# Moving the row sums of the modulation products from TensorE to VectorE in a two-block transformer kernel

### Which function is being tuned?

```python
mod = jax.nn.silu(c) @ w_ada[li] + b_ada[li]                       # w_ada: 1024 x 6144
sh1, sc1, gt1, sh2, sc2, gt2 = jnp.split(mod[:, None, :], N_MOD, axis=-1)
mc = jnp.split(jax.nn.silu(c_ctx) @ w_ada[li] + b_ada[li], N_MOD, axis=-1)
h_lat = modulate(layer_norm(x), sh1, sc1)
h_ctx = modulate(layer_norm(ctx), mc[0], mc[1])                    # only mc[0], mc[1] are used
```

### Which lines change?

Job ("ada", i) is gone, and with it the 32-column `csil`, the copy of its bank by ScalarE, and the constant `groupsum`. In its place VectorE forms the weighted sum over the eight row blocks itself, reading the weight unit in the ring: for a unit a and a vector v (two for a = 0 to 3, one for the others) it does one `tensor_scalar` and seven `scalar_tensor_tensor` on 128 x 512 tiles, each with one column of `csil` as its scalar. This is a piece, and there are sixteen. What is left in the row tile is, for every column, 128 partial sums, one in each partition. The adac job turns this tile by transposes and VectorE sums over the 128. In a piece each instruction needs the result of the one before, and waits for it by a semaphore (`link`).

Two tables set where this is done. `ADA_ROWS_BEHIND` says behind which job VectorE does a piece (if another engine empties that job, VectorE does the piece when it comes to that place in the list), and `ADA_SUM_BEHIND` behind which job the adac job stands. The adac jobs of units 6 and 8 are gone: those of 7 and 9 turn two rows at once. `adarow` has four rows instead of two. The weight unit of an ada is now released by VectorE (`ada_read`), and no more by TensorE. Independently of that, the third token tile is turned ahead of job cqkv 1, and the job fmeta stands behind fv 2 instead of fv 3.

```diff
+ADA_SUM_BEHIND = {("fv", 0): 0, ("fv", 2): 1, ("fgate", 0): 2, ("fgate", 3): 3, ("kr", 0): 4, ("fq", 1): 5, ("fk", 0): 7,
+                  ("mgate", 0): 9, ("mgate", 2): 10, ("mgate", 3): 11}
+ADA_ROWS_BEHIND = {("cqkv", 1): (0, 0), ("cqkv", 2): (0, 1), ("cmeta", 0): (1, 0), ("fv", 0): (1, 1), ("fv", 1): (2, 0),
+                   ("fv", 2): (2, 1), ("flog", 0): (3, 0), ("fgate", 0): (3, 1), ("fgate", 1): (4, 0), ("kr", 0): (5, 0),
...
@@ last_read
-                last = (name, j) if name == "ada" else ("cmeta", 0) if name == "cqkv" else ("fmeta", 0) if name == "fv" else (name, 3)
+                if name == "ada":
+                    return sem("ada_read"), max(n for n, piece in enumerate(ADA_ROWS_ORDER) if piece[0] == j) + 1
@@ job_matmuls
-            elif name == "ada":
-                pe.wait_ge(sem("csil_ready"), 1)
-                u = unit(FIRST_OF_UNIT[(name, i)])
-                for k in range(2):
-                    for gp in range(4):
-                        mm = pe.matmul(bank(A, 0, 512, (32 * gp, 32 * gp + 32)), csil[:, 2 * gp + k, :],
-                                       u[:, 2 * gp + k, :], start=(k == 0), stop=(k == 1))
             elif name == "adac":
-                pe.wait_ge(sem("ada_rows"), i + 1)
-                row = T("adarow", i % 2 * 512, 512)
+                pe.wait_ge(sem("ada_read"), max(n for n, piece in enumerate(ADA_ROWS_ORDER) if piece[0] == i) + 1)
                 if i in PERM:
-                    pe.wait_ge(sem("const_loaded"), 16)
-                    lo = i % 2 * 64
+                    both = T("adarow", ada_row(i - 1, 0), 2 * 512).rearrange("p (m k) -> p k m", k=KT)
                     for k in range(KT):
-                        mm = pe.matmul(bank(A, 2 * k, 2, (lo, lo + 64)),
-                                       row.rearrange("p (m k) -> p k m", k=KT)[:, k, :], C("groupsum"),
-                                       start=True, stop=True)
+                        mm = pe.transpose(bank(A + k // 4, k % 4 * P, P), both[:, k, :], ident)
                     return mm
-                for m in range(4):
-                    mm = pe.transpose(bank(A, m * P, P), row[:, m * P:m * P + P], ident)
+                for v in range(ada_vectors(i)):
+                    for m in range(4):
+                        mm = pe.transpose(bank(A + v, m * P, P), T("adarow", ada_row(i, v) + m * P, P), ident)
@@ job_empty
-                sums = ada_sum[:, i % 2]
-                e.tensor_reduce(sums, bank(A).rearrange("p (c g r) -> p c r g", c=4, g=4)[:, :, 0:2, :], AX, ALU.add)\
+                n = 8 if i in PERM else 4 * ada_vectors(i)
+                sums = ada_sum[:, i % 2, 0:n]
+                e.tensor_reduce(sums, PS[:, A * BANK:A * BANK + n * P].rearrange("p (c t) -> p c t", t=P), AX, ALU.add)\
                     .then_inc(sem("ada_summed"), 1)
@@ tiles_in
                 if (name, i) == ("cqkv", 1):
                     turn_x(1, 6)
-                if (name, i) == ("ada", 0):
-                    turn_x(2, 6)
+                    turn_x(2, 4)
@@ vector engine
+            def ada_rows(name, i):
+                if (name, i) not in ADA_ROWS_BEHIND:
+                    return
+                a, v = ADA_ROWS_BEHIND[name, i]
+                u = unit(UNIT_AT[("ada", a)])
...
+                row = T("adarow", ada_row(a, v), 512)
+                ins = dve.tensor_scalar(row, u[:, 0, :], csil[:, 0, v:v + 1], None, ALU.mult)
+                for k in range(1, KT):
+                    link(ins)
+                    ins = dve.scalar_tensor_tensor(out=row, in0=u[:, k, :], scalar=csil[:, k, v:v + 1], in1=row,
+                                                   op0=ALU.mult, op1=ALU.add)
+                ins.then_inc(sem("ada_read"), 1)
```

More of the change, by code:

```diff
@@ L140 @@
 JOBS = []
-_ada = 0
-for _name, _n, _engines in (("cqkv", 4, "d"), ("cmeta", 1, "d"), ("fv", 4, "da"), ("fmeta", 1, "d"), ("flog", 1, "d"),
-                            ("fgate", 4, "a"), ("cq", 2, "d"), ("ckv", 1, "d"), ("kr", 1, "d"), ("fq", 4, "da"), ("fk", 4, "da"), ("mgate", 4, "a")):
-    for _i in range(_n):
-        JOBS.append((PROJ1, _name, _i, _engines[_i % len(_engines)]))
-        if _n == 4 and _i % 2:
-            if _ada:
-                JOBS.append((PROJ1, "adac", _ada - 1, "d"))
-            JOBS.append((PROJ1, "ada", _ada, "a"))
-            _ada += 1
-JOBS.append((PROJ1, "adac", 11, "d"))
-assert _ada == 12
+ADA_SUM_BEHIND = {("fv", 0): 0, ("fv", 2): 1, ("fgate", 0): 2, ("fgate", 3): 3, ("kr", 0): 4, ("fq", 1): 5, ("fk", 0): 7,
+                  ("mgate", 0): 9, ("mgate", 2): 10, ("mgate", 3): 11}
+ADA_ROWS_BEHIND = {("cqkv", 1): (0, 0), ("cqkv", 2): (0, 1), ("cmeta", 0): (1, 0), ("fv", 0): (1, 1), ("fv", 1): (2, 0),
+                   ("fv", 2): (2, 1), ("flog", 0): (3, 0), ("fgate", 0): (3, 1), ("fgate", 1): (4, 0), ("kr", 0): (5, 0),
+                   ("fq", 0): (6, 0), ("fq", 1): (7, 0), ("fk", 0): (8, 0), ("fk", 1): (9, 0), ("mgate", 0): (10, 0),
+                   ("mgate", 1): (11, 0)}
+ADA_ROWS_ORDER = list(ADA_ROWS_BEHIND.values())
+for _name, _first, _n, _engines in (("cqkv", 0, 4, "d"), ("cmeta", 0, 1, "d"), ("fv", 0, 3, "da"), ("fmeta", 0, 1, "d"),
+                                    ("fv", 3, 4, "da"), ("flog", 0, 1, "d"), ("fgate", 0, 4, "a"), ("cq", 0, 2, "d"),
+                                    ("ckv", 0, 1, "d"), ("kr", 0, 1, "d"), ("fq", 0, 4, "da"), ("fk", 0, 4, "da"),
+                                    ("mgate", 0, 4, "a")):
+    for _i in range(_first, _n):
+        JOBS.append((PROJ1, _name, _i, _engines[_i % len(_engines)]))
+        if (_name, _i) in ADA_SUM_BEHIND:
+            JOBS.append((PROJ1, "adac", ADA_SUM_BEHIND[_name, _i], "d"))
 PROJ1_UNITS = []
-for _ph, _name, _i, _ in JOBS:
-    if _name == "ada" or (_name not in ("adac", "cmeta", "fmeta", "flog", "cq", "ckv", "kr") and _i == 0):
-        PROJ1_UNITS.append((_name, _i))
+for _i, _name in enumerate(("cqkv", "fv", "fgate", "fq", "fk", "mgate")):
+    PROJ1_UNITS += [(_name, 0), ("ada", 2 * _i), ("ada", 2 * _i + 1)]
 U_UP = len(PROJ1_UNITS)
@@ L414, in last_read @@
                 name, j = PROJ1_UNITS[i]
[L415 removed]
+                if name == "ada":
+                    return sem("ada_read"), max(n for n, piece in enumerate(ADA_ROWS_ORDER) if piece[0] == j) + 1
+                last = ("cmeta", 0) if name == "cqkv" else (name, 3)
                 return sem("job_done"), [n for n, a in enumerate(JOBS) if a[1:3] == last][0] + 1
@@ L706, in job_matmuls @@
             elif name == "flog":
-                pe.wait_ge(sem("slot_dve"), emptied([n for n, j in enumerate(JOBS) if j[1] == "fmeta"][0])[1])
+                pe.wait_ge(sem("slot_dve"), emptied([n for n, j in enumerate(JOBS) if j[1] == "cmeta"][0])[1])
                 for t in range(4):
@@ L892, in job_empty, with jobs_empty @@
             return copy(raw[:, i % 2, 259:771], bank(A))
-        def jobs_empty(e, which, phase, after=None):
+        def jobs_empty(e, which, phase, after=None, behind=None):
             for n, (ph, name, i, eng) in enumerate(JOBS):
-                if ph != phase or eng != which:
+                if ph != phase:
+                    continue
+                if eng != which:
+                    if behind:
+                        behind(name, i)
                     continue
@@ L2078, in _ @@
             dve.memset(T("small"), 1.0).then_inc(stage("small_clear"), 1)
-            dve.memset(T("csil"), 0.0).then_inc(stage("csil_clear"), 1)
             def scaled_x(t):
@@ L2136, in rope @@
                 return dve.tensor_tensor(o2, t[2], t[3], ALU.add)
+            def ada_rows(name, i):
[3 more added lines that the diff above has]
+                u = unit(UNIT_AT[("ada", a)])
+                if (a, v) == (0, 0):
+                    dve.wait_ge(sem("csil_ready"), 1)
+                if v == 0:
+                    dve.wait_ge(*loaded(UNIT_AT[("ada", a)]))
+                held = next((b for b in range(a - 1, -1, -1) for q in range(ada_vectors(b))
+                             if ada_row(b, q) == ada_row(a, v)), None)
+                if held is not None:
+                    reader = next(b for b in sorted(ADA_SUM_BEHIND.values()) if b >= held)
+                    dve.wait_ge(sem("job_done"), 1 + [n for n, j in enumerate(JOBS) if j[1:3] == ("adac", reader)][0])
+                row = T("adarow", ada_row(a, v), 512)
[5 more added lines that the diff above has]
+                ins.then_inc(sem("ada_read"), 1)
             def forget_sums(name, i):
                 if name == "cqkv" and i < 2:
-                    xT_half(2 + i, 6 if i == 0 else 0)
+                    xT_half(2 + i, 4 if i == 0 else 0)
                 if (name, i) == ("fv", 2):
```

49 lines of the change are left out of this document (22 added, 27 removed).

### What did one profiled run look like?

One profiled execution on the slowest core, in us unless ns is written; L12 is line 12 of the kernel. 1 busy time (PEld: TensorE's weight loads), 2 busy tenths in 40 slices (PEclk: granted clock), 3 DMA queues, 4 the chain that ended last, 5 costly groups with the idle time before them and its releaser, 6 DMA issues.

```text
span 1601.0 us, 32249 instructions
## 1 busy us (share of the span) xinstructions
PE 1455.7 (91%) x14257; PEld 829.8 (52%) x14257; DVE 663.6 (41%) x1306; ACT 411.0 (26%) x914; POOL 205.0 (13%) x220
## 2 busy tenths in 40 slices
PE   7999999899999998978899997892999988988986
PEld 4445757575554554757788885352333322323322
DVE  3111015454404926756666675276122222222224
ACT  3120125452200005645454553011100000000002
POOL 1200000310001111013333444020000000000000
PEclk9999999999999997989999999895999999999998
DMA  7455530410421111000000000805899999999992
GB/s 277 158 192 203 191 130 2 139 38 14 146 72 60 53 53 53 2 2 4 4 4 4 5 4 2 336 20 219 351 428 427 427 427 427 428 427 427 427 428 109
DMA packets 50731, 285.01 MB, mean 178 GB/s; under 512 B 3992, under 2 KB 7320, under 8 KB 37792
## 3 DMA queue, kind: packets, MB, share of 16 engines
q1 hardware_dynamic: 46736, 267.20, 41.3%
q0 software_dynamic: 2704, 10.18, 1.8%
q10 hardware_dynamic: 1152, 5.57, 0.9%
HBM read 276.63 MB, written 6.29 MB: 177 GB/s over the span
## 4 chain that ended last, share of the span: by engine, by line
PE 75%; issue 10%; DVE 8%; ACT 2%; DMA 2%; POOL 2%; ACTq 0%; DVEq 0%; SPq 0%; POOLq 0%
PE PS L1316 15%; PE PS L1102 7%; PE PS L718 7%; PE PS L1336 7%; PE PS L1633 3%; PE PS L583 3%; PE PS L564 3%; PE PS L1120 3%; PE PS L548 3%; PE PS L1354 3%; PE PS L1700 2%; PE PS L686 2%; PE PS L680 2%; PE PS L764 2%; PE PS L542 2%
## 5 line engine op out<-in xcount | busy, mean ns | idle before, releaser
L1316 PE MATMUL PS<-arena 128*64 128x512 f32 x304 | 142.7, 620 | 15.7 <-issue 15.7
L1318 PE MATMUL PS<-arena 128*64 128x512 f32 x304 | 142.8, 621 | 0.0
L776 PE MATMUL PS<-arena,ring 128*128 128x512 f32 (+1 forms) x368 | 127.6, 509 | 0.0
L718 PE MATMUL PS<-ring,arena 128*128 128x512 f32 (+1 forms) x256 | 110.3, 590 | 2.7 <-ACT arena L1767 2.7
L1316 PE MATMUL PS<-ring,arena 128*64 128x512 f32 x208 | 100.2, 633 | 10.3 <-issue 9.4
L1102 PE MATMUL PS<-arena 64*64 64x64 f32 x3776 | 92.6, 224 | 9.3 <-DVE arena L1415 3.9
L1318 PE MATMUL PS<-ring,arena 128*64 128x512 f32 x208 | 100.2, 633 | 0.0
L776 PEld LDWEIGHTS PS<-arena,ring 128*128 128x128 f32 x368 | 69.9, 190 | 57.6 <-issue 54.0
L1316 PEld LDWEIGHTS PS<-arena 128*64 128x64 f32 x304 | 41.7, 142 | 104.0 <-issue 103.4
L814 ACT ACTIVATE arena<-PS 128x512 f32<-128x512 f32 (+3 forms) x68 | 32.1, 497 | 240.2 <-PE PS L776 112.6
L640 DVE TENSOR_REDUCE arena<-PS 128x1 f32<-128x768 f32 (+4 forms) x96 | 62.7, 655 | 72.6 <-PE PS L548 25.4
(11 more groups left out here) (383 smaller groups left out, 2637.1 us busy)
## 6 DMA issues: line engine op xcount, KB each, us to landing
arena<-exp_w_down SPq DMA_DIRECT2D x20, 2048.0 KB, 35.1
arena<-exp_w_gate SPq DMA_DIRECT2D x19, 2048.0 KB, 30.3
arena<-exp_w_up SPq DMA_DIRECT2D x19, 2048.0 KB, 34.9
ring<-exp_w_gate SPq DMA_DIRECT2D x13, 2048.0 KB, 29.6
ring<-exp_w_up SPq DMA_DIRECT2D x13, 2048.0 KB, 34.1
ring<-w_ada SPq DMA_DIRECT2D x12, 2048.0 KB, 13.0
ring<-exp_w_down SPq DMA_DIRECT2D x12, 2048.0 KB, 35.7
ring<-w_in SPq DMA_DIRECT2D x9, 2048.0 KB, 15.0
```

What stands on the lines that cost most here:

```text
L718: mm = pe.matmul(bank(A, 0, n, (0, rows)), xT[:, k, first + i * P:first + i * P + rows], u[:, k, :], start=(k == 0), stop=(k == KT - 1))
L776: mm = pe.matmul(bank(b, 0, n), u[:, k, (i % 4) * P:(i % 4) * P + P], hT[:, k, t0:t0 + n], start=(k == 0), stop=(k == KT - 1))
L1316: pe.matmul(bank(c, 0, 512, (0, 64)), x, unit(u)[:, k, c * 512:c * 512 + 512], start=(n == 0 and k == 0), stop=(n == 1 and k == 3))
L1318: mm = pe.matmul(bank(c, 0, 512, (64, 128)), x, unit(u + 1)[:, k, c * 512:c * 512 + 512], start=(n == 0 and k == 0), stop=(n == 1 and k == 3))
```

### How fast was the old version?

| | us |
|---|---|
| median of 3 runs | 1601.27 (1600.54 to 1601.42) |
| the profiled execution | 1602.8 |
| its span, first to last instruction | 1601.0 |
| TensorE busy in the span | 1455.7 (91%) |
| VectorE busy in the span | 663.6 (41%) |
| ScalarE busy | 411.0 (26%) |
| GpSimd busy | 205.0 (13%) |

### What was expected?

TensorE was taken to bound the first stage, PROJ1. Its terms summed to -27.4 us, plus 1.5 us of wait at fgate 0: -25.9 us, from 1601.27 to 1575.4, with a range of 1571 to 1581.5 for eight in ten.

### What happened to the run time?

Faster: a run takes 1.7% less time than it did.

The changed kernel takes 1574.54 us (median of 4 runs, 1569.62 to 1574.75) beside 1601.35 (1600.54 to 1601.42, 4 runs) for the kernel before: a ratio of 0.9831, 95% interval 0.9819 to 0.9842. It is 27 us faster (25 to 29 by the interval). The forecast was 1575.4, with a range of 1571 to 1581.5. The profiled execution took 1569.62, with a span of 1567.5.

The account below looks back on a forecast made before the run.

Parts of the forecast that it names:

- What bounds the kernel: PROJ1, the first 226.6 us: TensorE busy 213.0, VectorE 37.5; work leaving TensorE leaves the time until another engine is later.
- the gain is given back: Rival, chance 0.04: expert weights arrive at a pace set from program start, so the DMA-bound end and 1601 us stay.
- The price of VectorE: Sixteen pieces in PROJ1: 0.54 us head plus seven linked accumulates of 0.785, 6.03 us each, 96 us in all.
- The permuted transposes: Two adac jobs of eight every-eighth-column transposes replace four permuted jobs: 2.0 us each, giving back 4.0 of 8.04.
- The lower bound of 0.87: Lowest time for a permuted transpose job, taken from a token tile's turn by eight transposes of adjacent columns.
- The wait at fgate 0: TensorE waits there for the slot adac 1 leaves: about 0.5 us, 1.5 with the memset term (0 to 4.1).
- My 1 us for a head beside a memset: Heads of pieces 2 and 3 beside GpSimd memsets: nothing or up to 3.6 us each; 1 us taken.
- cqkv 2, flog, the end: Cqkv 2 starts at 30.4 (1.0 us new), flog's 1.35 wait goes, the end saves 1.0, the last sum adds 0.5.
- The sum: Whole kernel: TensorE's -27.4 us plus 1.5 wait gives -25.9, so 1575.4; attention starts near 200.7.
- VectorE as the bound: Rival at PROJ1's start, chance 0.09: linked instructions of 1.0 us, pieces of 7.5, 9 us lost at fgate 0; 1584.
- The point at which it turns slower than before: Rival, chance 0.04: VectorE sets PROJ1's end from pieces of 9.5 us (31.5 + 16p + 37.5 + 6); 1614 at 10.3.

Follow-up runs that it names:

- the version with both changes: Changed kernel with adac 11 ahead of mgate 3 and GpSimd's four memsets held until piece (4, 0) is done; 1574.67 us, ratio 0.9831.
- three others with the same start: Changed kernel with permuted turns as plain matmuls, strided (1581.66 us) or on adjacent columns (1578.29), and with adac 11 ahead of mgate 3 (1574.46).
- the adjacent stationary: Kernel before, its four permuted adac jobs taking 64 adjacent columns as stationary instead of every eighth; 1596.71 us, one execution.
- the two moves: Kernel before with only token tile 2 turned ahead of cqkv 1 and fmeta behind fv 2; 1599.37 us, ratio 0.9976.
- adac 11 moved alone: Changed kernel with the last two TensorE jobs of PROJ1 exchanged, adac 11 ahead of mgate 3; 1574.46 us, ratio 0.9817.

### Why was the prediction right, point by point?

*What bounds the kernel.* Right in the main. PROJ1 was TensorE's, and most of the time saved there came through to the end: 31 us in the traces at mq, 27 to 29 between the medians of the first run, of its repeat and of the version with both changes. The rival "the gain is given back", by which the time stays at 1601, is out. That 2 to 4 us are given back is not; the stages behind did not all keep their lengths (the attention 1.4 us longer, the scan stage 373.2 to 379.9).

*The price of VectorE.* Right: 752 ns and 0.035 for 749 and 0.04; a piece of 5.91 us for 6.03. The head is the cheaper part, 486 ns instead of 500. That the whole of it is hidden is what the pieces without accumulates show. VectorE was ready for fgate 0 at 73.56 and TensorE at 73.81, where the prediction had 76.0 and 75.7 (and called the 0.3 between them about 0.5), both sides some 2 us early and the difference right to 0.6.

*The permuted transposes.* Mis-sized: 2.0 us a job, measured 0.89, so 2.2 us of the sum. I scaled the 0.126 us pass of the earlier trace rows by the number of columns. The runs show that the stride was indeed the cause of that 0.126, and that the same load in plain passes does take 0.23 (my figure was 0.25), but a transpose doesn't pay it. The lower bound of 0.87 was the right row, since it was the only one of a transpose. The Trainium skill's rule ("SBUF — State Buffer", the cacheline note in "Door 1: The DMA port swizzle") agrees with the plain matmul, where every eighth column is loaded at half the pace, and not with the transposes, where the measurement decides. That the 16-byte line is the reason was not tested, since no other stride was run.

*The wait at fgate 0.* I took 1.5 us (0 to 4.1). The two traces of the changed kernel have none; three others with the same start have 2.86, plus 1.7 of clock (8.80 for 7.09), which the sum did not have at all. My 1 us for a head beside a memset was a mean of cases: in these five traces it costs 0.1 or 3.0. Of the Trainium skill's rule ("SBUF — State Buffer", "Who interferes with whom") both halves are borne out: the head, with a single input, waited for memsets, and the accumulates, with two inputs beside a memset that reads nothing, did not. That the head runs in a two-port mode no run here shows.

*cqkv 2, flog, the end.* Cqkv 2 starts at 28.8, not 30.4: the first projection took 7.61 for 8.86 and began 0.3 earlier. That is not the change's: the same job takes 7.70 and 8.50 in two kernels that share the old start (the adjacent stationary, the two moves), and 8.86 in the changed kernel with one more instruction. No wait at flog. At the end the 0.69 us sum is there. What was left out: pairs of projections no longer have an ada job ahead of them and take 13.74 us instead of 13.93, some 1.1 us over the stage.

*The sum.* Stage end 200.7 predicted, 194.3 measured. The 6.4 us are 2.2 (transposes), 1.5 (wait), 1.6 (first projection) and 1.1 (pace of the pairs). The median came out at the forecast because three of the four runs were 5 us longer than the profiled one: this offset the terms that I had too dear, and its cause is not shown. A hit within 1 us is therefore partly luck. The saving in PROJ1 was forecast 20% short (26 for 32.4), and 1.6 of the 32.4 is the first projection, which took 7.51 to 8.86 us in the traces of both kernels, and none of the change's.

*The rivals.* VectorE as the bound is real and begins soon: 0.25 us of room at fgate 0, 8.8 us lost with a piece of 6.7, 18 with 8.0 (medians, against the changed kernel run again). The rival had priced only the instructions, six times the excess: that is 4.7 of the 8.8; a head beside a memset (1.4) and the clock behind the wait (2.7) are the rest. The point at which it turns slower than before, 9.5 us by the formula, was not measured itself, but the formula gave the stage end at 11.9 us to within 1.1.

### What carries over to other kernels?

Moving work to an idle engine is worth what it frees on the bound one, as long as each hand-over is met. Compute that for the tightest place and not from the average: here VectorE had 58 us of room in the stage and 0.25 at one place. Behind such a wait count the clock too: waits of 2.9 to 8 us here cost 1.5 to 2.7 us more in the job behind them. And when a saving of a few microseconds is to be judged, read the stage in the trace, since another stage may scatter by more, and take out what scatters in the stage itself.

### What did the runs show of the hardware?

- A VectorE tensor_scalar with both ends in SBUF doesn't run beside a GpSimd memset: 0.48 us alone and 0.60 to 3.88 when it met one, by how much of the memset was left, always ending about 0.3 us behind the memset (3.88 is in the kernel with every piece done twice). A scalar_tensor_tensor (752 ns) and a copy from PSUM (0.59) run beside it undisturbed.
- A float32 matmul whose stationary is every eighth column takes twice the time a pass (0.126 for 0.064 with 64 columns, 0.23 for 0.111 with 128); eight float32 transposes of the same columns take 0.89 for 0.87.
- Behind waits of 2.9 to 8 us the job fgate 0 took 8.56 to 9.75 us instead of 7.09. Behind waits of 3.66 us and more the granted clock began at 0.50; behind that of 2.86 it was 0.77 over the first 1.6 us and 0.50 over the next 1.5.
- At the start of the attention stage the granted clock fell to 0.50 in the trace before and in that of the changed kernel, and stayed at 1.00 in the one with adac 11 moved alone; the stage took 59.9, 61.3 and 58.8 us.
